# Hybrid decoder block on eight cores: smaller, differently paced loads of the down projection's weights

## The chip, the cores and the metric

The kernel runs on the 8 cores of one Trainium2 chip. Each core owns 64 of the 512 sequence rows and reads all of the layer's weights from HBM itself; no core waits for another. The metric is the device time in microseconds of the slowest core. TensorE (PE) multiplies, VectorE (DVE) and ScalarE (ACT) do the elementwise work, GpSimd (POOL) builds masks at the start, and SyncE (SP) issues every DMA.

## The reference, cut to what matters

```
for l in range(DEPTH):                                   # DEPTH = 1, D_MODEL = 1024, D_FF = 2816, SEQ = 512
    h = rms_norm(x, attn_norm[l])
    x = x + hybrid_mixer(h, cos, sin, w_in[l], ..., w_out[l])
    h = rms_norm(x, ffn_norm[l])
    x = x + swiglu(h, w_ffn_gate[l], w_ffn_up[l], w_ffn_down[l])

def swiglu(h, w_gate, w_up, w_down):
    return (jax.nn.silu(h @ w_gate) * (h @ w_up)) @ w_down
```

All is float32. The change concerns the last product alone: a (64 rows of a core) x 2816 times w_down, 2816 x 1024, which is 11.0 MB of weights.

## The kernel before

**Weights.** The host lays all weights out as one stream, in the order of use. `PANELS` lists the panels: name, number of k-steps (128 rows of the weight each), columns per k-step, and how many k-steps go into one transfer. From it the lines 98 to 114 make `CHUNKS`, one DMA each. A transfer lies in HBM so that each of the 128 partitions gets one contiguous run: 4 k-steps of 512 float32 columns are 8 KB per partition and 1 MB in all. MB and KB are powers of two here (a MB is 1.049 million bytes); GB/s are decimal, as in the profile.

**Down projection.** It is two panels, `down0` and `down1`, each 22 k-steps of 512 columns (256 KB a k-step): first one half of the output's columns over all of k, then the other. Before, `down0` comes as five transfers of 1 MB and one of 512 KB, and `down1` as four of 1 MB, two of 512 KB and two of 256 KB, the last ones being the last bytes of the stream.

**Slots.** A transfer lands in a slot of 8 KB per partition. There are 13 slots and 9 more that come free as earlier tiles die. `PLACE` gives each transfer its slot and the transfer whose use by PE frees it.

**Pacing.** SP runs one list of DMAs in order (lines 403 to 412): it waits on `pe_steps` until the slot is free (line 407), then, from the panel `out` on, for the landing of an earlier transfer (line 410), then issues (line 412). `PACED_BY` holds which: the transfers between that one and the one to be issued add up to at least `AHEAD` = 2 MB, so that 2.0 to 2.75 MB of issued weights can still be on their way when a new transfer is issued. A transfer has landed when all 16 DMA engines have raised its semaphore; each engine carries 8 of the 128 partitions.

**Use.** `pair_panel` (lines 998 to 1011) waits for a transfer at its first k-step and does two matmuls per k-step, on two halves of the array (lines 1009 and 1010). After `down0` DVE adds 256 columns to the residual `x_ab` (line 942) and SP stores them (line 419); after `down1` the same for the other 256 columns, which ends the kernel. Ahead of the two panels stand the gate and up panels `fg0` to `fu2`.

Of the kernel before, what the change touches and what calls it, by code (L numbers as in the profile page):

```python
# [30 lines left out]
P = 128  # L31
# [14 lines left out]
FK = F // P  # L46
# [12 lines left out]
PANELS = [("kga", K, KGA_W, 4, 2), ("kb", K, 512, 4, 2), ("q", K, 1024, 0, 2), ("gate0", K, 1024, 0, 2),  # L59
          ("kva", K, 2 * P, 2, 8), ("rqg", K, 768, 0, 2), ("vg", K, 512, 4, 4), ("gate1", K, 1024, 0, 2),  # L60
          ("gate2", K, 1024, 0, 2), ("br0", 4, 1024, 0, 2), ("vb", K, 512, 4, 4),
          ("br2", 4, 1024, 0, 2), ("br1", 4, 1024, 0, 2),
          ("out", K, 1024, 0, 2)]
FW = [512, 512, FH - 1024]
for _i, _w in enumerate(FW):
    PANELS += [(f"fg{_i}", K, 2 * _w, 0, 2), (f"fu{_i}", K, 2 * _w, 0, 2)]
PANELS += [("down0", FK, 512, 0, 4), ("down1", FK, 512, 0, (4, 4, 4, 4, 2, 2, 1, 1))]

CHUNK = 8192

# [22 lines left out]
AT = {}  # L93
# [39 lines left out]
    PLACE.append((_s, _uses[_s], _dep))  # L133

AHEAD = 2 * P * CHUNK
PACED_FROM = AT["out", 0][0]
PACED_BY = {}
for _i in range(PACED_FROM, len(CHUNKS)):
    _j, _bytes = _i - 1, 0
    while _bytes < AHEAD:  # L140
        _bytes += P * CHUNKS[_j][1] * 4
        _j -= 1
    PACED_BY[_i] = _j
# [1298 lines left out]
```

## Time and profile before

| what | us |
|---|---|
| device time, median of 3 runs | 238.65 (238.23 to 238.87) |
| device time of the profiled execution | 238.23 |
| span of its slowest core (core 6) | 236.7 |
| spans of the eight cores | 234.6 to 236.7 |
| core 6: PE busy | 224.2 (95%) |
| core 6: first issue of down weights | 192.24 |
| core 6: last matmul starts | 233.71 |

The span is the time from the first to the last instruction on a core; 1.5 us lie outside it. Times in the rows are us from the start of the span of core 6, the slowest. The granted TensorE clock is 1.00 on that core throughout, the higher of its two levels (2.4 GHz).

### The profile page before, as it was taken

What the parts mean: (1) busy time and instruction counts of PE and PEld (TensorE: products, weight loads), DVE (VectorE), ACT (ScalarE), POOL (GpSimd) and SP (SyncE); (2) the same over time, 40 slices, a digit from 0 to 9 for tenths busy, and PEclk for the clock granted to TensorE, in tenths of its full rate; (3) what the DMA queues carried; (4) which work ended last, traced back from release to release, by engine and by line L of the source; (5) the groups of instructions that cost most, each with busy time, mean ns of one, the idle gap of its engine ahead of it and who ended that gap; (6) DMA issues with size and microseconds to landing.
All of it is one profiled execution on the core that took longest, in us unless ns stands there. A gap on an engine that the chain in (4) does not pass through costs nothing.

```text
span 236.7 us, 4131 instructions; the slowest of 8 cores (234.6 to 236.7 us)
## 1 busy us (share of the span) xinstructions
PE 224.2 (95%) x1417; PEld 140.8 (59%) x1417; DVE 101.4 (43%) x273; ACT 69.8 (29%) x137; POOL 10.9 (5%) x36
## 2 busy tenths in 40 slices
PE   7599999999999999998999999999999999999665
PEld 7599888533948888433536888646433333455442
DVE  2488896557799974157542221041313021210000
ACT  4478520727674241576121220400101010000000
POOL 6730000000000000000000000000000000000000
PEclk9999999999999999999999999999999999999999
DMA  5999999999999999999999999999999999999991
GB/s 159 250 323 357 325 343 336 345 344 348 331 336 320 318 324 341 350 338 346 336 346 329 345 342 339 338 332 341 332 328 325 334 341 346 327 323 339 328 335 60
DMA packets 12693, 76.35 MB, mean 323 GB/s; under 512 B 1408, under 2 KB 1792, under 8 KB 5504
## 3 DMA queue, kind: packets, MB, share of 16 engines
q1 hardware_dynamic: 12672, 76.08, 96.0%
q8 instruction: 12, 0.20, 0.3%
q14 instruction: 9, 0.07, 0.1%
HBM read 75.81 MB, written 0.26 MB: 321 GB/s over the span
## 4 chain that ended last, share of the span: by engine, by line
DMA 57%; PE 39%; issue 1%; SPq 1%; ACT 0%; DVE 0%; DVEq 0%; ACTq 0%
DMA ring<-in_weights 54%; PE PS L963 26%; PE PS L1009 10%; DMA x_all<-in_x_T 3%; PE PS L1082 1%; PE PS L1097 1%; SPq L412 0%; PE PS L1051 0%; PE PS L1010 0%; PE PS L1071 0%; PE PS L1039 0%; PE PS L1106 0%; PE PS L1038 0%; ACT whi L494 0%; DVE x_ab L942 0%
## 5 line engine op out<-in xcount | busy, mean ns | idle before, releaser
L1010 PE MATMUL PS<-ring,hO 128*64 128x512 f32 (+1 forms) x176 | 73.1, 567 | 0.0
L1009 PE MATMUL PS<-ring,hO 128*64 128x512 f32 (+1 forms) x176 | 73.1, 567 | 0.0
L1009 PEld LDWEIGHTS PS<-ring,hO 128*64 128x64 f32 x176 | 23.1, 137 | 40.7 <-issue 40.5
L963 PE MATMUL PS<-whi,hT_h 128*128 128x512 f32 (+2 forms) x144 | 39.1, 366 | 2.4 <-ACT whi L494 2.4
L963 PE MATMUL PS<-ring_lo,hT_h 128*128 128x512 f32 (+2 forms) x144 | 37.5, 355 | 0.0
L963 PE MATMUL PS<-whi,hT_l 128*128 128x512 f32 (+2 forms) x144 | 37.5, 355 | 0.0
L494 ACT ACTIVATE whi<-ring 128x512 fp32r<-128x512 f32 (+2 forms) x40 | 20.6, 541 | 32.3 <-PE PS L963 23.8
L963 PEld LDWEIGHTS PS<-whi,hT_h 128*128 128x128 f32 x144 | 24.6, 189 | 7.2 <-issue 4.2
L675 DVE TENSOR_TENSOR ring_lo<-ring,whi 128x512 fp32r<-128x512 f32 (+2 forms) x40 | 22.3, 589 | 13.3 <-ACT whi L494 12.5
L963 PEld LDWEIGHTS PS<-ring_lo,hT_h 128*128 128x128 f32 x144 | 25.3, 188 | 3.9
L963 PEld LDWEIGHTS PS<-whi,hT_l 128*128 128x128 f32 x144 | 25.4, 188 | 3.8
L1009 PE MATMUL PS<-ring,aT 128*64 128x256 f32 x88 | 20.3, 381 | 4.9 <-DMA ring<-in_weights 4.9
L1010 PEld LDWEIGHTS PS<-ring,hO 128*64 128x64 f32 x176 | 23.1, 137 | 0.0
L1010 PE MATMUL PS<-ring,aT 128*64 128x256 f32 x88 | 20.5, 383 | 0.0
L1009 PEld LDWEIGHTS PS<-ring,aT 128*64 128x64 f32 x88 | 11.4, 137 | 12.1 <-issue 7.9
L1010 PEld LDWEIGHTS PS<-ring,aT 128*64 128x64 f32 x88 | 11.4, 137 | 0.0
L630 ACT ACTIVATE th<-PS,rr 128x512 f32<-128x512 f32 (+1 forms) x3 | 2.0, 651 | 31.8 <-PE PS L1010 22.3
L942 DVE TENSOR_TENSOR x_ab<-x_ab,PS 128x256 f32<-128x256 f32 x2 | 0.8, 421 | 20.6 <-PE PS L1010 20.6
L742 DVE SCALAR_TENSOR_TENSOR hT_l<-x_all,hT_h 128x512 fp32r<-128x512 f32 x8 | 6.3, 791 | 7.4 <-ACT hT_h L504 7.4
L937 DVE COPY aT<-PS 128x256 f32<-128x256 f32 (+1 forms) x6 | 2.1, 397 | 15.0 <-PE PS L1267 15.0
L504 ACT ACTIVATE hT_h<-x_all 128x512 fp32r<-128x512 f32 x8 | 5.7, 716 | 6.7 <-DMA x_all<-in_x_T 5.3
L1021 PE MATMUL PS<-ring,mT 128*64 128x256 f32 x32 | 7.6, 384 | 0.0
(271 smaller groups left out, 242.4 us busy)
## 6 DMA issues: line engine op xcount, KB each, us to landing
ring<-in_weights SPq DMA_DIRECT2D x56, 1024.0 KB, 11.0
ring<-in_weights SPq DMA_DIRECT2D x12, 768.0 KB, 10.1
ring<-in_weights SPq DMA_DIRECT2D x7, 512.0 KB, 11.7
ring<-in_weights SPq DMA_DIRECT2D x4, 272.0 KB, 8.1
x_all<-in_x_T SPq DMA_DIRECT2D x2, 512.0 KB, 7.3
x_all<-in_x_T SPq DMA_DIRECT2D x1, 768.0 KB, 10.7
ring<-in_weights SPq DMA_DIRECT2D x2, 256.0 KB, 6.6
x_all<-in_x_head SPq DMA_DIRECT2D x1, 264.0 KB, 3.2
```

The lines of the kernel that those rows point to most:

```text
L494: A(whi[n % HI_RING][:, 0:w], slot_of(name, k, 0, w), ACT.Copy).then_inc(hi_done, 1)
L504: A(hT_h[:, k, :], xT[:, k, :], ACT.Copy, scale=gcol[:, k:k + 1]).then_inc(hT_hi, 1)
L630: A(th[:, 0:FW[g]], PS[:, BANK[f"fg{g}"], 0:FW[g]], ACT.Tanh, scale=rr[:, 7:8]).then_inc(f_tanh, 1)
L675: V.tensor_tensor(lo_of(name, k, w), slot_of(name, k, 0, w), whi[n % HI_RING][:, 0:w].bitcast(F32), ALU.subtract).then_inc(lo_done, 1)
L742: V.scalar_tensor_tensor(hT_l[:, k, :], xT[:, k, :], gcol[:, k:k + 1], hT_h[:, k, :].bitcast(F32), ALU.mult, ALU.subtract).then_inc(hT_lo, 1)
L937: last = V.tensor_copy(aT[:, 11 * h + 4 * g:11 * h + 4 * g + n, :], PS[:, 2 + g % 2, 0:w] .rearrange("p (k h n) -> p k h n", h=2, n=OWN)[: ...
L963: return mm(PS[:, KV_BANK[name][j], c0:c0 + w], (hT_l if part == 1 else hT_h)[:, k, rows], weights_, start=k == 0 and part == 0 and not (s ...
L1009: mm(PS[0:OWN, BANK[name], 0:a], lhs, slot_of(name, k, 0, a), start=k == 0, stop=k == kt - 1)
L1010: mm(PS[OWN:P, BANK[name], 0:a], lhs, slot_of(name, k, a, w), start=k == 0, stop=k == kt - 1).then_inc(pe_steps, 1)
L1021: last = mm(PS[OWN:P, bank, 0:256], lhs, slot_of(name, k, 512 + 256 * n, 768 + 256 * n), start=k == 0, stop=k == kt - 1)
L1082: mm(PS[:, 2 + t // 2, (t % 2) * GK:(t % 2 + 1) * GK], m[:, :], rows, start=n == 0, stop=n == len(parts) - 1)
L1097: last = tr(PS[:, 2 + i % 2, t * P:(t + 1) * P], kb[:, t, 2 * i:2 * i + 2, :] .rearrange("p h d -> p (h d)"), ident[:, :])
```

## The change

Both panels of the down projection are cut into transfers of 2 k-steps (512 KB); the last four k-steps of `down1` come as one transfer each (256 KB). The 14 transfers of the stage become 24. For them a second bound, `AHEAD_DOWN` = 1.5 MB, takes the place of `AHEAD` in the loop that fills `PACED_BY`: 1.5 to 2.0 MB can still be on their way when one is issued. The bytes, their order in the stream, the matmuls and their order stay as they are. Every later line number grows by one.

```
 FW = [512, 512, FH - 1024]
 for _i, _w in enumerate(FW):
     PANELS += [(f"fg{_i}", K, 2 * _w, 0, 2), (f"fu{_i}", K, 2 * _w, 0, 2)]
-PANELS += [("down0", FK, 512, 0, 4), ("down1", FK, 512, 0, (4, 4, 4, 4, 2, 2, 1, 1))]
+PANELS += [("down0", FK, 512, 0, 2), ("down1", FK, 512, 0, (2, 2, 2, 2, 2, 2, 2, 2, 2, 1, 1, 1, 1))]
 
...
 AHEAD = 2 * P * CHUNK
+AHEAD_DOWN = 3 * P * CHUNK // 2
 PACED_FROM = AT["out", 0][0]
 PACED_BY = {}
 for _i in range(PACED_FROM, len(CHUNKS)):
     _j, _bytes = _i - 1, 0
-    while _bytes < AHEAD:
+    while _bytes < (AHEAD if _i < AT["down0", 0][0] else AHEAD_DOWN):
         _bytes += P * CHUNKS[_j][1] * 4
         _j -= 1
     PACED_BY[_i] = _j
```

On SP, where the last transfer of `fu2` and the first ones of `down0` are issued, this stands before. `ring3` is the tile of slot 3, 128x1536 and 128x2048 are partitions by float32 elements, and `w_landed0` is the landing of what was loaded into slot 0.

```order
L412 DMA ring3_46<-in_weights 128x1536 [waits pe_steps,w_landed14]
L412 DMA ring15_58<-in_weights 128x2048 [waits pe_steps,w_landed0]
L412 DMA ring16_59<-in_weights 128x2048 [waits pe_steps,w_landed1]
L412 DMA ring4_47<-in_weights 128x2048 [waits pe_steps,w_landed3]
L412 DMA ring5_48<-in_weights 128x2048 [waits pe_steps,w_landed15]
L412 DMA ring6_49<-in_weights 128x2048 [waits pe_steps,w_landed16]
```

And this at the same place in the changed kernel:

```order
L413 DMA ring3_46<-in_weights 128x1536 [waits pe_steps,w_landed14]
L413 DMA ring15_58<-in_weights 128x1024 [waits pe_steps,w_landed1]
L413 DMA ring16_59<-in_weights 128x1024 [waits pe_steps,w_landed1]
L413 DMA ring4_47<-in_weights 128x1024 [waits pe_steps,w_landed2]
L413 DMA ring5_48<-in_weights 128x1024 [waits pe_steps,w_landed3]
L413 DMA ring6_49<-in_weights 128x1024 [waits pe_steps,w_landed15]
```

The first down transfer now waits for slot 1, the second transfer of `fu2`, and no longer for slot 0, the first one; each row moves half as many elements.

On PE, at the end of the program, the last six k-steps of `down1` before (`aT` is the transposed hidden row tile):

```order
L1009 MATMUL PS<-ring20_63,aT_98 64x256 [waits w_landed20]
L1010 MATMUL PS<-ring20_63,aT_98 64x256
L1009 MATMUL PS<-ring20_63,aT_98 64x256
L1010 MATMUL PS<-ring20_63,aT_98 64x256
L1009 MATMUL PS<-ring9_52,aT_98 64x256 [waits w_landed9]
L1010 MATMUL PS<-ring9_52,aT_98 64x256
L1009 MATMUL PS<-ring9_52,aT_98 64x256
L1010 MATMUL PS<-ring9_52,aT_98 64x256
L1009 MATMUL PS<-ring10_53,aT_98 64x256 [waits w_landed10]
L1010 MATMUL PS<-ring10_53,aT_98 64x256
L1009 MATMUL PS<-ring21_64,aT_98 64x256 [waits w_landed21]
L1010 MATMUL PS<-ring21_64,aT_98 64x256
```

And the last six in the changed kernel:

```order
L1010 MATMUL PS<-ring1_44,aT_98 64x256 [waits w_landed1]
L1011 MATMUL PS<-ring1_44,aT_98 64x256
L1010 MATMUL PS<-ring1_44,aT_98 64x256
L1011 MATMUL PS<-ring1_44,aT_98 64x256
L1010 MATMUL PS<-ring2_45,aT_98 64x256 [waits w_landed2]
L1011 MATMUL PS<-ring2_45,aT_98 64x256
L1010 MATMUL PS<-ring3_46,aT_98 64x256 [waits w_landed3]
L1011 MATMUL PS<-ring3_46,aT_98 64x256
L1010 MATMUL PS<-ring15_58,aT_98 64x256 [waits w_landed15]
L1011 MATMUL PS<-ring15_58,aT_98 64x256
L1010 MATMUL PS<-ring16_59,aT_98 64x256 [waits w_landed16]
L1011 MATMUL PS<-ring16_59,aT_98 64x256
```

The matmuls are the same; the k-steps 18 and 19 now wait for their own transfers, where they shared one.

## Rows read from the trace of the kernel before

**Rows 1.** All cores: span and mean granted TensorE clock.

```profile
core 3: 234.6 us, clock 1.000
...
core 6: 236.7 us, clock 1.000
...
die 0 (median of its cores): 235.6 us, clock 0.996
die 1 (median of its cores): 236.2 us, clock 1.000
```

**Rows 2.** The page's 40 slices: DMA busy share in tenths, and rate.

```profile
DMA  5999999999999999999999999999999999999991
GB/s 159 250 323 357 325 343 336 345 344 348 331 336 320 318 324 341 350 338 346 336 346 329 345 342 339 338 332 341 332 328 325 334 341 346 327 323 339 328 335 60
```

**Rows 3.** The chain that ended last: start, length, what.

```profile
212.05 10.51 DMA ring<-in_weights
...
223.11 8.89 DMA ring<-in_weights
...
234.20 0.42 DVE x_ab L942
```

**Rows 4.** Who waited for whom, 192 to 227 (SP) and 192 on (PE).

```profile
SPq L410 <- DMA ring<-in_weights: 30.3, 11, 4.8
```

```profile
PE PS L1009 <- DMA ring<-in_weights: 4.9, 5, 1.5
```

**Rows 5.** Timeline: start, length, instruction; SP's queue early, PE and SP at the end.

```profile
7.35 1.97 SPq L412 DMA_DIRECT2D ring<-in_weights  x3
```

```profile
232.14 0.40 PE L1009 MATMUL PS<-ring,aT 128*64 128x256 f32 x1 [0.22 <-DMA ring<-in_weights]
...
232.59 0.38 PE L1009 MATMUL PS<-ring,aT 128*64 128x256 f32 x1
...
233.46 0.38 PE L1009 MATMUL PS<-ring,aT 128*64 128x256 f32 x1
...
233.71 0.38 PE L1010 MATMUL PS<-ring,aT 128*64 128x256 f32 x1
```

```profile
234.70 0.34 SPq L419 DMA_DIRECT2D out<-x_ab  x1
```

**Rows 6.** By stretch: length, busy of PE, PEld, DVE, ACT, POOL, clock, DMA share, GB/s.

```profile
15.00:23.00 8.00, 8.00 (x61) 7.69 (x60) 6.65 (x16) 7.13 (x15) 0.00 (x0) 1.00 1.03 343
23.00:39.00 16.00, 16.00 (x79) 13.41 (x78) 12.59 (x32) 5.13 (x10) 0.00 (x0) 1.00 1.00 339
39.00:99.00 60.00, 60.00 (x322) 39.78 (x320) 41.68 (x96) 29.85 (x51) 0.00 (x0) 1.00 0.99 334
...
192.00:216.00 24.00, 24.00 (x163) 11.61 (x161) 3.20 (x7) 0.58 (x1) 0.00 (x0) 1.00 1.00 334
216.00:231.00 15.00, 10.36 (x92) 6.67 (x88) 0.42 (x1) 0.00 (x0) 0.00 (x0) 1.00 0.98 332
```

**Rows 7.** The last transfer of the stream: when issued, us to landing.

```profile
L412 SPq DMA_DIRECT2D ring<-in_weights x1: 328/328/328, 226.5 to 226.5; - x1
...
DMA to landing us min/median/max: 6.7/6.7/6.7
```

**Rows 8.** By stretch, columns as in rows 6, in steps of 1 us near the end.

```profile
220.00:221.00 1.00, 1.00 (x14) 0.79 (x11) 0.00 (x0) 0.00 (x0) 0.00 (x0) 1.00 0.95 303
...
223.00:224.00 1.00, 1.00 (x12) 0.80 (x10) 0.00 (x0) 0.00 (x0) 0.00 (x0) 1.00 0.85 303
...
230.00:231.00 1.00, 1.00 (x12) 0.69 (x10) 0.00 (x0) 0.00 (x0) 0.00 (x0) 1.00 0.89 326
231.00:232.00 1.00, 0.92 (x10) 0.38 (x5) 0.00 (x0) 0.00 (x0) 0.00 (x0) 1.00 0.32 117
232.00:233.00 1.00, 0.86 (x8) 0.74 (x10) 0.00 (x0) 0.00 (x0) 0.00 (x0) 1.00 0.17 54
233.00:234.00 1.00, 1.00 (x11) 0.44 (x6) 0.00 (x0) 0.00 (x0) 0.00 (x0) 1.00 0.01 5
```

**Rows 9.** The last of the four early transfers of 512 KB: issue, us to landing.

```profile
L412 SPq DMA_DIRECT2D ring<-in_weights x2: 537/574/612, 8.1 to 8.8; - x2
...
DMA to landing us min/median/max: 13.6/14.1/14.5
```

**Rows 10.** The page's DMA issues: count, KB each, median us to landing.

```profile
x_all<-in_x_head SPq DMA_DIRECT2D x1, 264.0 KB, 3.2
```

More of the change, by code:

```diff
@@ L66 @@
     PANELS += [(f"fg{_i}", K, 2 * _w, 0, 2), (f"fu{_i}", K, 2 * _w, 0, 2)]
-PANELS += [("down0", FK, 512, 0, 4), ("down1", FK, 512, 0, (4, 4, 4, 4, 2, 2, 1, 1))]
+PANELS += [("down0", FK, 512, 0, 2), ("down1", FK, 512, 0, (2, 2, 2, 2, 2, 2, 2, 2, 2, 1, 1, 1, 1))]
 CHUNK = 8192
@@ L135 @@
 AHEAD = 2 * P * CHUNK
+AHEAD_DOWN = 3 * P * CHUNK // 2
 PACED_FROM = AT["out", 0][0]
@@ L139 @@
     _j, _bytes = _i - 1, 0
-    while _bytes < AHEAD:
+    while _bytes < (AHEAD if _i < AT["down0", 0][0] else AHEAD_DOWN):
         _bytes += P * CHUNKS[_j][1] * 4
```

## Prediction

> **What bounds the kernel now.** I read the spans of all cores first: the eight cores end within 2.1 us of each other, the two dies within 0.6 us, and the clock is full [rows 1]. So there is one program to explain, on core 6. The 40 slices come next. The DMA engines are busy at 90% or more from the second slice to the last but one, and from the third slice on they move 318 to 357 GB/s, whatever is being computed [rows 2]. The page calls PE busy for 95% of the span, but the chain that ended last is, in the last 60 us, a chain of weight transfers, one waiting for the landing of another [rows 3], and in the stage that the change touches the only waits are SP's and PE's for landings: SP idles 30.3 us at the pacing wait in 11 waits and never for a slot, PE idles 4.9 us in 5 waits [rows 4]. A k-step of the down projection takes PE 0.44 us (three of them from 232.14 to 233.46 [rows 5]); its 256 KB take 262144 / 334e3 = 0.78 us to arrive [rows 6]. PE is nearly twice as fast as the data. The kernel ends when the weights have arrived, plus a short tail.
>
> The tail: the last transfer is issued at 226.5 and lands 6.7 us later, at 233.2 [rows 7]. The one with the k-steps 18 and 19 lands at 223.11 + 8.89 = 232.00 [rows 3]. PE starts these at 232.14, and the last k-step at 233.46 [rows 5]. The residual add follows at 234.20 [rows 3], the store at 234.70 [rows 5], and the span ends at 236.7. From the last landing to the end it is 3.5 us.
>
> One more thing has to be seen in the stretches of 1 us. Up to 231 nearly all DMA engines work (0.89 in the last full one), then the share is 0.32, 0.17 and 0.01 [rows 8]. In engines that is 5, then 3. So most engines have done their share of the stream by 231.0 to 231.2, and a few trail them by about 2.1 us; a transfer counts as landed only when the last engine has delivered.
>
> **The change, part by part.**
>
> *More issues on SP: 0.* 24 transfers in place of 14. Three issues in a row took 1.97 us, 0.66 each, the dearest case [rows 5]; the 10 more would take 6.6 us of SP, out of the 30.3 us that it idles in this stage [rows 4]. Behind them in SP's list stand the two stores; the first has long ceased to matter, the second waits for DVE. If SP's idleness were gone, the cost would be the whole 6.6 us, but that is far off.
>
> *More waits on PE: 0.* Ten more, each at a k-step where PE is ahead of the data anyway. Slots are no new wait either: the new ones reach back to transfers of `fg2`, `fu2` and the first two of `down0`, which PE has long used by then.
>
> *Smaller transfers, hence 4 KB instead of 8 KB per partition: 0, with bounds of -0.9 and +0.9.* The trace has four transfers of 512 KB, early on: issued from 5.9 to 8.8, the last of them lands 14.5 us later, at 23.3 [rows 9], and the stretch 15 to 23, in which most of them arrive, shows 343 GB/s, against 339 and 334 in stretches of 1 MB and 768 KB ones [rows 6]. The stage is 11534336 bytes, 34.5 us at 334 GB/s; 343 would give 33.6, the gain of 0.9. I take nothing, since the rate moves by as much among stretches with equal transfers [rows 2], and give the loss the same size.
>
> The Trainium skill has a rule against this edit: in "DMA: Bandwidth & Descriptors", section "Rules for kernel authors", it asks for 1 MiB or more per DMA for full bandwidth. The stretch with 512 KB transfers does not bear it out for a queue that is kept full; what it would give here is in the rivals.
>
> *The end of the stream: -0.1.* Now k-step 18 and the three behind it (1.3 us of PE, from 232.14 to 233.46 [rows 5]) start at one landing, so that the last k-step begins at 233.46 although its data were there at 233.2. With the k-steps 18 to 21 in four transfers, PE waits for the last alone; 0.14 us after its landing, as at 232.00 to 232.14, is 233.34. That is 0.1 us.
>
> *A thinner queue: -0.1, with bounds of -1.7 and +1.8.* This is the part that can count. When SP's pacing wait ends, the trailing engine has 2 MB of issued work ahead before and 1.5 MB after; at 334 GB/s these last 6.3 and 4.7 us. A leading engine, 2.1 us further on, has 4.2 and 2.6 us left. How long does new work take to reach an engine? The load of 264 KB on an empty queue took 3.2 us to land [rows 10], of which 270336 / 334e3 = 0.8 us is transport; so 2.4 us are latency. Before, 4.2 is well over 2.4. After, 2.6 is just over it. So the leading engines will stand at the edge of running dry, and the trailing ones (4.7 against 2.4) never will. As the trailing ones set every landing, an idle leader costs nothing by itself. If the bound is the supply behind the engines, a leader's pause even gives the trailing ones more. The best case is that all 16 end together: the work left at 231.0 is 0.32 + 0.17 + 0.01 = 0.50 us of 16 engines, which ends at 231.5 instead of 233.2, a gain of 1.7. The worst is that the pauses hit the trailing engines too: the DMA share has stretches of 0.95 in this stage [rows 8], and 5% of the 36 us from 195 to 231 are 1.8 us. With the lead limited to 4.7 - 2.4 = 2.3 us and already at 2.1, little moves: I take a gain of 0.1.
>
> The Trainium skill states the ground for the good case: "HBM Reference", section "Specifications (TRN2)", gives two cores that stream from one HBM domain about 358 GB/s each, below what one core's engines can move. The trace is near that, 331 to 343 GB/s at a share of 1.00.
>
> **Sum.** 0 + 0 + 0 - 0.1 - 0.1 = -0.2 us on the profiled execution, 238.23 (span 236.7 and 1.5 around it), so 238.0; against the median of the runs, 238.65, which lies 0.4 above that execution, it is 238.4.
>
> **The rivals.**
>
> *A. The trailing engines catch up.* The shallow queue holds the leaders back for all of the stage, what they don't draw goes to the trailing ones, and the last landing moves by 0.8 to the full 1.7 us. For it: the supply seems shared, as the rate is the same in all stages [rows 2]. Against it: the part of the stream that isn't paced at all (39 to 99) and the paced one (192 to 216) both run at 334 GB/s [rows 6], and the lead that 1.5 MB allows is about what there is. Price: -1.3, so 237.3.
>
> *B. The queue runs dry: slower.* The DMA engines themselves stand idle, from about 195 us on, at each of the 24 issues, because the latency of 2.4 us isn't covered for enough of the engines. Price: 5% of 36 us, 1.8 us, so 240.4; a single stretch at 0.85 [rows 8], were it the rule after every one of the 10 added issues, would give 10 x 0.15 = 1.5. It decides as soon as most engines lead the slowest one by over 2.3 us, as a landing then comes too late for them. For it: the margin (2.6 against 2.4) is hardly one. Against it: only the trailing engines count at the end.
>
> The Trainium skill would put a price on each transfer here ("DMA: Bandwidth & Descriptors", "Anatomy of one DMA": about 2.0 us fixed and then 436 GB/s); taken as serial, ten more would be 20 us, which no overlap of transfers in this trace allows, and as an estimate of the latency to be covered it is near the 2.4 us of the row.
>
> *C. The change does nothing that counts.* PE's earlier starts are hidden behind the data, the pacing is hidden in the queue, and the engines' spread at the end stays. That is 238.65 and falls within the forecast's case.
>
> **How the numbers follow.** Forecast (with C), a change of at most 0.3%, which is about what a measurement of this kernel can tell from no change, 0.7 us: 0.53. A: 0.27, and 0.03 of the like from a better rate with 4 KB rows, together 0.30 faster. B: 0.17. So 0.30 faster, 0.53 within 0.3%, 0.17 slower. The range reaches to the middle of A, 237.1, and to 239.8 in B, leaving out A's full gain and the upper half of B, about 0.15 in all.
>
> **What would show it.** The DMA share of 1 us stretches between 196 and 231: still 0.95 to 1.03 in the forecast, 0.90 or less again and again in B. The rate there: 330 to 340 GB/s. The shares after the stream's bulk is done: 0.32 and 0.17 again in the forecast, one steep drop in A. Landings: a transfer of 512 KB issued with 1.5 MB ahead should land after about 2 MB / 334 GB/s, 6.3 us. SP's waits of this stage should be shorter and about 20 in number, with none for a slot. PE's waits should become about twenty short ones with about the same sum. The last k-step should begin 0.14 us after the last landing. The prediction is wrong if the end of the stream, not the tail behind it, moves by more than 0.7 us in either direction, above all if the share dips, which my estimate of the latency excludes only narrowly.

## The result: slower by 0.4%

| | before | changed |
|---|---|---|
| device time, median of 10 runs each | 238.51 us (238.12 to 239.16) | 239.72 us (238.91 to 242.64) |
| ratio to before | 1 | 1.0044, 95% interval 1.0029 to 1.0059 |
| span of the slowest core, profiled execution | 236.7 | 237.7 |
| mean of the eight cores' spans | 235.8 | 236.9 |

The ratio stands for 1.05 us; here and below, ratios leave out executions that lie over 1.5% above the fastest of the same kernel or in which the cores of one die ran at a lower clock, of which the changed kernel had two here, at 242.6 us. In both, one core alone ended at about 241 us and the others by 238.7; no trace of them was kept, and their cause is open. The profiled execution of the changed kernel took 239.29 us.

All times in the rows below are from the start of the core's own span. First the spans and mean granted clocks of the changed kernel, against [rows 1]:

```profile
core 0: 237.5 us, clock 0.993
core 1: 237.3 us, clock 1.000
core 2: 235.7 us, clock 0.998
core 3: 237.3 us, clock 0.986
core 4: 237.7 us, clock 0.992
core 5: 236.6 us, clock 0.998
core 6: 236.6 us, clock 0.991
core 7: 236.3 us, clock 0.991
```

Six of the eight cores end later than before, by 0.3 to 2.7 us, and two 0.1 and 0.3 us earlier, so it is nothing that befell one of them. Now the changed kernel's slowest core, 4, in the stretches of [rows 6] that hold the down projection, columns as there:

```profile
180.00:192.00 12.00, 12.00 (x58) 4.06 (x56) 2.58 (x5) 0.69 (x1) 0.00 (x0) 1.00 1.00 342
192.00:216.00 24.00, 24.00 (x163) 11.61 (x161) 3.20 (x7) 0.58 (x1) 0.00 (x0) 1.00 0.99 314
216.00:231.00 15.00, 10.74 (x90) 6.17 (x88) 0.42 (x1) 0.00 (x0) 0.00 (x0) 0.98 1.01 333
```

Up to 192 the rate is as it was: from 120 to 180 us the eight cores move 336.9 GB/s on average before and 336.8 after. From 192 to 216 it is 314 GB/s in place of 334, and here is the first surprise: at a DMA share of 0.99. The engines are as busy on average and carry less. One core says little, since a core's rate moves by 10 GB/s; so take the same 29 us on all eight. Before (the last number of each row is GB/s, the one ahead of it the share), cores 1 and 6:

```profile
200.00:229.00 29.00, 27.24 (x218) 15.62 (x216) 2.88 (x7) 0.58 (x1) 0.00 (x0) 1.00 0.99 337
...
200.00:229.00 29.00, 24.45 (x192) 13.82 (x187) 2.88 (x7) 0.58 (x1) 0.00 (x0) 1.00 0.98 329
```

The eight are 328, 337, 335, 336, 335, 329, 329 and 339: mean 333.5. After, cores 0 and 6:

```profile
200.00:229.00 29.00, 27.11 (x209) 14.83 (x207) 2.99 (x8) 0.58 (x1) 0.00 (x0) 1.00 0.99 319
...
200.00:229.00 29.00, 27.43 (x213) 14.96 (x211) 2.87 (x7) 0.58 (x1) 0.00 (x0) 1.00 1.01 313
```

The eight are 319, 319, 320, 318, 317, 321, 313 and 323: mean 318.8, and no core of the one kernel reaches the range of the other. The data of 29 us at 333.5 GB/s take 30.3 us at 318.8: 1.3 us more, which is enough for the whole loss.

The mean of 0.99 hides some unrest. In stretches of 1 us from 196 to 229 on all eight cores (264 of them), the share is 0.90 or less 37 times before and 51 times after, and 0.85 or less 10 and 22 times. It isn't capped at 1 either: core 2 reads 1.63 in one such stretch after the change and 0.57 in the next. So a mean of 0.99 does not show that no engine ever stood idle.

The end of the stream, [rows 8], after: cores 0 and 4, for core 4 with the clock (third number from the right) at 0.50.

```profile
231.00:232.00 1.00, 0.83 (x9) 0.57 (x8) 0.00 (x0) 0.00 (x0) 0.00 (x0) 1.00 1.01 375
232.00:233.00 1.00, 0.90 (x10) 0.42 (x8) 0.00 (x0) 0.00 (x0) 0.00 (x0) 1.00 1.05 397
233.00:234.00 1.00, 1.00 (x8) 0.27 (x6) 0.00 (x0) 0.00 (x0) 0.00 (x0) 1.00 0.46 160
234.00:235.00 1.00, 0.76 (x6) 0.23 (x4) 0.13 (x1) 0.00 (x0) 0.00 (x0) 1.00 0.00 0
```

```profile
231.00:232.00 1.00, 1.00 (x6) 0.68 (x8) 0.00 (x0) 0.00 (x0) 0.00 (x0) 0.50 0.88 321
232.00:233.00 1.00, 1.00 (x6) 0.54 (x5) 0.00 (x0) 0.00 (x0) 0.00 (x0) 0.50 0.27 102
```

On core 0 the share goes from 1.05 to 0.46 to nothing, where before it trailed off over 0.32 and 0.17. The engines were pulled together, as rival A had it, but not towards an earlier end. From 231 to 232 the share was 0.01 to 0.33 on the eight cores before, and is 0.33 to 1.11 now. The traces also record when each of the 16 engines reports its part of a transfer. Over the transfers that land from 200 to 229 us, on all cores, the last engine reports 3.0 us after the first on average before (2.1 to 4.0), and 1.8 us after.

The last landing of weights, on cores 0 to 7, was at 232.5, 232.0, 232.6, 231.2, 232.6, 232.8, 233.2 and 232.4 before, mean 232.4; it is at 234.0, 233.7, 232.3, 233.0, 233.3, 233.2, 233.3 and 232.9 after, mean 233.2. So 0.8 us of the 1.0 us by which the mean span grew lie in the stream, and the rest behind it.

The waits of the stage on core 4, SP's from 192 to 228 and PE's from 192 on, against [rows 4]:

```profile
SPq L411 <- DMA ring<-in_weights: 26.7, 21, 4.2
```

```profile
PE PS L1010 <- DMA ring<-in_weights: 4.3, 6, 1.8
```

SP waits 21 times for landings and never for a slot. PE's wait hasn't grown; it comes in 6 waits, where the prediction had about twenty.

Last, PE at the end of core 4 (start, length), against [rows 5]:

```profile
230.88 0.66 PE L1010 MATMUL PS<-ring,aT 128*64 128x256 f32 x1 [1.77 <-DMA ring<-in_weights]
...
231.75 0.63 PE L1010 MATMUL PS<-ring,aT 128*64 128x256 f32 x1
...
234.46 0.38 PE L1010 MATMUL PS<-ring,aT 128*64 128x256 f32 x1
...
234.68 0.38 PE L1010 MATMUL PS<-ring,aT 128*64 128x256 f32 x1
```

The transfer it waits for at 230.88 came late, 8.0 us after its issue at 222.8, and PE had been idle for 1.8 us. The k-step from 230.88 takes 0.87 us, to 231.75, twice the 0.44 of before: the granted clock was at the lower level, 1.2 GHz. The last transfer of this core landed at 226.7 + 6.6 = 233.3:

```profile
L413 SPq DMA_DIRECT2D ring<-in_weights x1: 330/330/330, 226.7 to 226.7; - x1
...
DMA to landing us min/median/max: 6.6/6.6/6.6
```

That is when it landed before on the slowest core, 6 (and 0.7 us later than on core 4 itself); but the last k-step begins at 234.46, over 1.1 us after its data. From the last landing to the end it is 4.4 us here, against 3.5. On core 0, at full clock, the last landing was at 234.0 and the last k-step began at 234.11. Of the eight cores only 3 and 4, the two with a low clock here, have such a tail, 4.3 and 4.4 us; the others have 3.3 to 3.6, where all had 3.3 to 3.5 before.

### The profile page after: what moved, and what is told of

Its sections match the earlier page's. It is cut to its first block, busy times and chain, and to the rows that moved or that the text cites. A ratio compares the mean times of both kernels' runs of the same rounds, so it can differ in the third digit from the quotient of the medians.

```text
span 237.7 us, 4170 instructions; the slowest of 8 cores (235.7 to 237.7 us)
## 1 busy us (share of the span) xinstructions
PE 225.4 (95%) x1416; PEld 140.7 (59%) x1417; DVE 101.5 (43%) x273; ACT 69.8 (29%) x137; POOL 10.9 (5%) x36
## 4 chain that ended last, share of the span: by engine, by line
DMA 57%; PE 40%; issue 1%; SPq 0%; ACT 0%; DVE 0%; DVEq 0%; ACTq 0%
DMA ring<-in_weights 54%; PE PS L964 26%; PE PS L1010 11%; DMA x_all<-in_x_T 3%; PE PS L1083 1%; PE PS L1098 1%; PE PS L1052 0%; PE PS L1011 0%; PE PS L1072 0%; PE PS L1039 0%; PE PS L1107 0%; PE PS L1040 0%; SPq L413 0%; DVE x_ab L943 0%; ACT whi L495 0%
## 5 line engine op out<-in xcount | busy, mean ns | idle before, releaser
L1010 PE MATMUL PS<-ring,aT 128*64 128x256 f32 x88 | 21.9, 400 | 4.3 <-DMA ring<-in_weights 4.3
L1011 PE MATMUL PS<-ring,aT 128*64 128x256 f32 x88 | 22.1, 402 | 0.0
L1010 PEld LDWEIGHTS PS<-ring,aT 128*64 128x64 f32 x88 | 12.0, 144 | 12.8 <-issue 8.6
L1011 PEld LDWEIGHTS PS<-ring,aT 128*64 128x64 f32 x88 | 12.0, 144 | 0.0
```

The source lines that it names most:

```text
L1010: mm(PS[0:OWN, BANK[name], 0:a], lhs, slot_of(name, k, 0, a), start=k == 0, stop=k == kt - 1)
L1011: mm(PS[OWN:P, BANK[name], 0:a], lhs, slot_of(name, k, a, w), start=k == 0, stop=k == kt - 1).then_inc(pe_steps, 1)
```

## The experiments

The runs went to several chips, of different speed; they are named here by their numbers. Each ratio is against the kernel before on the same chip. Rates are means over the eight cores of one profiled execution, from 200 to 229 us. They aren't free of the chip either: in the untouched stretch from 120 to 180 us they are 335 to 338 GB/s on chips 4, 2 and 12, but 327 to 331 on chips 0 and 7. So is the loss itself: the changed kernel gave ratios of 1.0044, 1.0082 and 1.0097 on three chips.

Two theories at the start. **Q**: the queue of 1.5 MB is too thin. **S**: the smaller transfers cost the time, by their rows of 4 KB or by their number. Beside them **C**: a part is the clock of TensorE at the end.

**Each half of the change alone** (both on chip 4). The pieces, with the old bound:

```
-AHEAD_DOWN = 3 * P * CHUNK // 2
+AHEAD_DOWN = 2 * P * CHUNK
```

> The pieces of 512 KB and 256 KB of the changed kernel, with the old bound of 2 MB for the pacing. Theory Q (the thinner queue costs the time): the loss is gone, 238.4 to 238.7, and the DMA rate from 192 to 216 is back from 314 to 334 GB/s. Theory S (the smaller transfers cost it, by their 4 KB rows or by their number): the time stays near the changed kernel's, 239.3 to 239.8, and the rate stays at 314 to 320 GB/s at a DMA share of 0.99 to 1.00.

Measured: ratio 1.0012, interval 0.9999 to 1.0026. Rate 329.4 GB/s.

And the bound, with the old pieces (against the changed kernel):

```
-PANELS += [("down0", FK, 512, 0, 2), ("down1", FK, 512, 0, (2, 2, 2, 2, 2, 2, 2, 2, 2, 1, 1, 1, 1))]
+PANELS += [("down0", FK, 512, 0, 4), ("down1", FK, 512, 0, (4, 4, 4, 4, 2, 2, 1, 1))]
```

> The old pieces of 1 MB for the down projection, paced at 1.5 MB. Theory Q: as slow as the changed kernel or slower, 239.3 to 240, with shares below 0.97. Theory S: as before, 238.4 to 238.7. In both the last landing should trail the median engine less than the 2.3 us of before if it was the pacing that pulled the engines together.

Measured: ratio 1.0026, interval 1.0008 to 1.0043. Rate 325.1 GB/s, at shares of 0.98 to 1.00. Neither theory had it all: 0.6 us with the bound, 0.3 us with the pieces (whose interval still holds zero), 0.9 us together where the whole change has 1.05, on another chip. Theory Q had expected shares below 0.97, and that missed. The pacing does pull the engines together: the last engine reports 2.2 us after the median one in the kernel before, 1.3 with the bound alone, 1.8 with the pieces alone, 1.1 with both.

**How deep the queue must be.** On chip 2, the changed kernel with `AHEAD_DOWN = P * CHUNK`, 1 MB:

> The changed kernel with the bound of the down transfers at 1 MB in place of 1.5 MB. Theory Q (the queue is too thin): each step down costs more than the last; 2 MB gave a ratio of 1.0012, 1.5 MB 1.0044, so 1 MB should be at 1.015 or more, over 242 us, with a DMA share clearly under 0.95 from 200 to 229 and a rate under 300 GB/s. If the number of transfers is what counts, it stays at 1.0044, near 239.6.

Measured: ratio 1.0278, interval 1.0256 to 1.0301, nearly twice the loss that I had set as the least. Rate 276.3 GB/s, and now the share falls too. Two of its cores, 4 and 7:

```profile
200.00:229.00 29.00, 24.70 (x179) 13.60 (x177) 2.88 (x7) 0.58 (x1) 0.00 (x0) 0.95 0.94 265
...
200.00:229.00 29.00, 24.25 (x181) 12.58 (x175) 2.88 (x7) 0.58 (x1) 0.00 (x0) 1.00 0.86 275
```

With `AHEAD_DOWN = 3 * P * CHUNK`, 3 MB, on the same chip:

> The same pieces with the bound at 3 MB. Theory Q: 2 MB was already enough or nearly so, and this gives 238.4 to 238.7, ratio 0.999 to 1.001. Theory S, for the part that is left at 2 MB (1.0012): the pieces keep costing 0.3 us however deep the queue is, 238.8, ratio 1.001 to 1.003.

Measured: ratio 1.0026, interval 1.0007 to 1.0045. Rate 331.3 GB/s. The deeper queue doesn't take back the part of the pieces. That matters, since smaller pieces also thin the queue somewhat: right after an issue, 2 MB and a piece of 1 MB are on their way before, 2 MB and a piece of 512 KB with the pieces alone.

The old pieces with the bound at 1 MB, so that rows and transfers stay large, on chip 7:

> The old pieces of 1 MB with the bound at 1 MB (1.0 to 1.5 MB are on their way at an issue), as a second dose of the pacing alone; 1.5 MB gave 1.0026. Theory Q, that the pacing costs through engines that run dry: clearly slower, ratio 1.010 to 1.025, a DMA share under 0.97 from 200 to 229 and a rate under 315 GB/s, with rows of 8 KB throughout. If the pacing was harmless and only the small pieces made the bound of 1 MB cost 1.028: 1.002 to 1.005.

Measured: ratio 1.0236, interval 1.0160 to 1.0312, from three executions. Rate 282.8 GB/s at a mean share of 0.905. Core 3 and core 5:

```profile
200.00:229.00 29.00, 24.06 (x171) 13.01 (x167) 2.98 (x8) 0.58 (x1) 0.00 (x0) 0.94 0.88 266
...
200.00:229.00 29.00, 23.96 (x171) 12.95 (x169) 3.16 (x8) 0.58 (x1) 0.00 (x0) 0.94 0.85 270
```

This settles that a thin queue costs time by itself: with rows of 8 KB and 14 transfers, against the kernel before with its 2 MB, the bound alone costs 0.3% at 1.5 MB (chip 4) and 2.4% at 1 MB (chip 7, where the whole change costs 1.0%). The two sizes come from different chips; their order does not hang on that.

In which way the rate falls is best seen on chip 2, where three runs differ in nothing of the stream but the bound (the one at 1.5 MB is the run with light matmuls below). With 3, 1.5 and 1 MB the rate is 331.3, 318.9 and 276.3 GB/s, the mean share 1.00, 1.00 and 0.91, and the rate per busy share 332, 320 and 305. So at 1.5 MB only the second number has fallen, and at 1 MB both have. The changed kernel of the result section agrees, 333.5 / 0.990 = 337 before and 318.8 / 0.994 = 321 after.

And the old pieces with 3 MB, in search of something faster than both, on chip 0:

> The old pieces of 1 MB with the bound for the down stage at 3 MB: the candidate for the fastest version. If a queue of 2 MB still costs a little, 0.2 to 0.5 us faster than before, ratio 0.998 to 0.999. If 2 MB is enough, 0.999 to 1.001. Then the change went to the wrong side, and there was nothing to gain on the other.

Measured: ratio 0.9995, interval 0.9944 to 1.0047, on a chip with a wide spread. Rate 334.5 GB/s, close to the 333.5 of before. The interval would hide a gain or a loss of half a per cent, more than all that 1.5 MB cost.

**What the pieces cost.** Rows of 4 KB in transfers of 1 MB. My first attempt only wrote the access pattern as two rows:

```
-                src = bass.AP(weights.tensor, first, [[cols, P], [1, cols]])
-                sp_.dma_start(ring[s][:, 0:cols], src).then_inc(w_landed[s], 16)
+                if i >= AT["down0", 0][0] and cols > 1024:
+                    src = bass.AP(weights.tensor, first, [[cols, P], [1024, cols // 1024], [1, 1024]])
+                    sp_.dma_start(ring[s][:, 0:cols].rearrange("p (a b) -> p a b", b=1024), src).then_inc(w_landed[s], 16)
```

> The kernel before, with each down transfer of 1 MB described as two rows of 4 KB per partition in place of one of 8 KB; transfers, landings and pacing as before. If the 4 KB rows are what costs (a part of theory S), the rate from 192 to 216 falls to 314 to 320 GB/s and the time rises by about 0.8 us to 239.3. If only the number of transfers counts, or theory Q holds, it stays at 238.5. Should the page count as many packets under 8 KB as for the kernel before, the rows were merged and the run says nothing.

Measured: ratio 1.0002, interval 0.9979 to 1.0025, and the page's packet count was that of the kernel before, to the packet:

```profile
DMA packets 12693, 76.35 MB, mean 323 GB/s; under 512 B 1408, under 2 KB 1792, under 8 KB 5504
```

The rows had been merged, so it says nothing on rows. It is a repeat of the kernel before on chip 4, and useful as that: its rate is 335.8 GB/s, against which the pieces alone (329.4) and the bound alone (325.1) on the same chip lose 2 and 3%. The second attempt, on chip 2, lays the weights out in HBM so that they can't be merged (`[[1024, P], [P * 1024, 2], [1, 1024]]` as the source of a 1 MB transfer, and the host's stream in blocks of two k-steps):

> The kernel before, with the weights of each down transfer of 1 MB laid out in HBM as two blocks of 512 KB, so that one transfer reads two rows of 4 KB per partition that can't be merged (the page should count some 8000 packets under 8 KB in place of 5504). Transfers, landings and pacing are as before. If 4 KB rows cost time by themselves: 238.8 or more and a rate of 330 GB/s or less from 200 to 229, where the kernel before has 329 to 340 by core. If not: 238.4 to 238.5, and what the smaller pieces cost lies in their number or their landing.

Measured: ratio 1.0007, interval 0.9993 to 1.0021, rate 331.4 GB/s. The rows were 4 KB now:

```profile
DMA packets 13845, 76.35 MB, mean 321 GB/s; under 512 B 1408, under 2 KB 1792, under 8 KB 7808
```

Rates of 331.4 here, and of 329.4 and 331.3 in the two runs with 512 KB pieces, against 333.5 to 335.8 in three runs with 8 KB rows, all point to a loss of 1 to 2%, 0.3 to 0.6 us of this stage, if the chips are set aside; the timed ratios give 0.2 us for the rows alone and 0.3 for the pieces, and neither excludes zero.

All of the down projection in 44 transfers of 256 KB, rows of 2 KB, bound 2 MB, on chip 0:

```
+PANELS += [("down0", FK, 512, 0, 1), ("down1", FK, 512, 0, 1)]
```

> All of the down projection in transfers of 256 KB, 44 of them, at the old bound of 2 MB. 24 transfers at that bound gave 1.0012 [0.9999, 1.0026] against 14. If each transfer more costs time, 30 more give three times that, 1.003 to 1.005, 0.8 to 1.2 us. If the number is free while the queue is deep enough, 1.000 to 1.002. Below 2 KB per partition the rows get shorter too, so that a loss would be by the pieces as such, not by their number alone.

Measured: ratio 1.0056, interval 1.0012 to 1.0100. In its profile cores 2 and 3 ran at a clock of 0.81 and are left out; the other six move 309 GB/s on average, at shares of 0.97 to 1.01, where the run with 1 MB pieces and 3 MB ahead moved 334.5 on the same chip. Core 5:

```profile
200.00:229.00 29.00, 26.91 (x193) 12.66 (x191) 2.87 (x7) 0.58 (x1) 0.00 (x0) 1.00 1.01 317
```

So pieces of 256 KB do cost, with the queue held at 2 MB. That they cost more than pieces of 512 KB rests on the rates, from different chips; the intervals of the two ratios overlap. Rows of 2 KB, the number of transfers and the smaller amount right after an issue were not parted.

**The clock at the end.** Keep PE busy between the k-steps, in the changed kernel. First, on chip 4, two full-array matmuls behind each k-step from 4 to 20 of `down1`:

```
+                    if name == "down1" and 4 <= k < kt - 1:
+                        for _ in range(2):
+                            mm(PS[:, 7, 0:P], ones[:, :], ones[:, :], start=True, stop=True)
```

> The changed kernel with two more matmuls of 128 columns into an unused bank behind each k-step of the second down panel from k-step 4 to 20, 0.22 us each time, which still leaves a k-step under the 0.78 us that its data take. Theory C (a part of the loss is the clock of TensorE, which stood at 0.5 from 230.3 to 233.7 on core 4 and made its tail 4.4 us where it is 3.4 elsewhere): no core shows a low clock from 200 us on, tails are 3.4 to 3.5 us on all cores, and the time falls by 0.3 to 0.6 us to 238.8 to 239.1. If the clock is by the way, it stays at 239.3 to 239.7.

Measured: ratio 1.0406, interval 1.0382 to 1.0429. I had counted on 0.22 us for the two together; they are dearer:

```profile
222.57 0.71 PE L1015 MATMUL PS<-ones 128*128 128x128 f32 x4
223.21 0.43 PE L1010 MATMUL PS<-ring,aT 128*64 128x256 f32 x1
...
223.79 0.71 PE L1015 MATMUL PS<-ones 128*128 128x128 f32 x4
224.44 0.43 PE L1010 MATMUL PS<-ring,aT 128*64 128x256 f32 x1
```

A k-step now takes 1.23 us (223.21 to 224.44), over the 0.78 that its data take, and PE is the bound. The run says nothing on what the clock costs. Then, on chip 2, a lighter pair, in the form of the matmuls around it:

```
+                    if name == "down1" and k < kt - 2:
+                        mm(PS[0:OWN, 7, 0:P], ones[:, 0:OWN], ones[:, :], start=True, stop=True)
+                        mm(PS[OWN:P, 7, 0:P], ones[:, 0:OWN], ones[:, :], start=True, stop=True)
```

> The changed kernel with one pair of matmuls more, 64 columns of weights and 128 of data each, behind each k-step of the second down panel up to k-step 19, 0.2 us each time. The two full-array matmuls per k-step of the run before took 0.8 us and made PE the bound. Theory C (the low clock of TensorE makes a part of the loss): no low clock from 220 us on, every core's tail from last landing to end is 3.4 to 3.6 us, and the time falls by 0.1 to 0.5 us, to 239.1 to 239.5. If the clock is by the way: 239.6 as for the changed kernel.

Measured: ratio 1.0097, interval 1.0061 to 1.0133, slower than the changed kernel in the result section, though not than on chips 0 and 7. The clock was full on all cores from 216 to 235, but PE on the slowest core had hardly an idle moment left (29.00 of 29.00 us busy from 200 to 229), and the pairs ran into the last k-steps. So the same with `k < 16`, which leaves the last six alone, and the changed kernel beside it, on chip 0:

> The changed kernel once more, as the yardstick for the three beside it. Ratio 1.003 to 1.006; tails of 3.4 us, and of 4.2 or more on cores whose clock is low at the end.

> The changed kernel with the light pair of matmuls only behind k-steps 0 to 15 of the second down panel, so that the last six k-steps run at 0.43 us each, as without it. Theory C (the low clock at the end costs a part): no low clock from 220 us on and no tail over 3.6 us; the median is 0.2 to 0.5 us under that of the changed kernel beside it. If the clock matters little to the slowest core: the same within 0.2 us. If the run is slower than the changed kernel, the extra work itself is in the way, and the run says nothing on the clock.

Measured: 1.0082 (1.0020 to 1.0143) for the changed kernel, 1.0069 (1.0021 to 1.0118) with the pairs. And again, on chip 7:

> The changed kernel as the yardstick once more, since the chip before had a wide spread. Ratio 1.003 to 1.006.

> The changed kernel with the light pair of matmuls behind k-steps 0 to 15 of the second down panel. Its profile had no low clock from 120 us on, where the changed kernel's had four such stretches on four cores; the times could not tell them apart. Theory C: 0.2 to 0.5 us under the changed kernel beside it. If the clock matters little to the slowest core, within 0.2 us of it; if slower, the extra matmuls cost something themselves.

Measured: 1.0097 (1.0067 to 1.0126) and 1.0051 (1.0013 to 1.0089). And a third time, with the pairs also in the kernel before:

> The kernel before with the light pair of matmuls behind k-steps 0 to 15 of the second down panel: the candidate for a version that beats both. If the kernel before loses something now and then to a low clock in its last stage too: ratio 0.997 to 0.999. If not: 0.999 to 1.001. If the extra matmuls cost something: above 1.001.

> The changed kernel, yardstick for the run beside it; ratio 1.003 to 1.010, as the chips so far gave 1.0044, 1.0082 and 1.0097.

> The changed kernel with the light pair of matmuls behind k-steps 0 to 15. Theory C: again below its neighbour, as on the last two chips (1.0069 against 1.0082, 1.0051 against 1.0097), by 0.2 to 1.0 us. If the two are equal within 0.2 us, or this one is slower, the clock's share in the loss isn't shown.

These three, on chip 12, gave no ratios; too few executions could be compared. Those that can are two of the kernel before, 238.0 and 238.4 us, and two of it with the pairs, 239.3 and 239.4; one of the changed kernel, 240.4, and three of it with the pairs, 240.1 to 241.7. Few as they are, none leans to a gain by the pairs.

What the profiles show is plain: with the light pairs, no core's clock is under 1.00 from 216 to 235, in any of the three profiles of the changed kernel that have ratios (24 cores). In the changed kernel's own, two of eight cores are (3 and 4), then four of eight, then two of eight. With the pieces alone, the bound alone or the bound at 3 MB none was; with the pieces and 1 MB, on chip 2, six were. Core 2 of the runs on chip 7, without and with the pairs:

```profile
216.00:235.00 19.00, 14.47 (x106) 8.59 (x104) 0.42 (x1) 0.00 (x0) 0.00 (x0) 0.91 0.98 307
```

```profile
216.00:235.00 19.00, 16.07 (x172) 11.99 (x170) 0.42 (x1) 0.00 (x0) 0.00 (x0) 1.00 0.98 314
```

What it means for the time isn't shown. On chips 0 and 7 the ratios lean to a gain, 0.1 and 0.5%, with overlapping intervals, and on chip 12 the times lean the other way. With a busy PE the kernel is still slower than before, by intervals that leave out 1, so the clock isn't all of the loss. That it is the smaller part follows from the landings of the two profiled executions, 0.8 of 1.0 us, and not from these runs.

## Why the prediction was wrong, point by point

The direction was missed: I gave 238.4 and no measurable change; it is 1.05 us slower. That the median, 239.72, still lies under the upper end of the range, 239.8, is owed to the width of that range and not to the reasoning. The time was rival B's kind, at 0.6 of its price of 1.8 us; I had given a slower kernel 0.17.

*The bound of the kernel*: right. The stream of weights sets the end, PE and SP have slack, and the loss was found in the stream.

*More issues, more waits, slots: 0*: right. SP still waits 26.7 us for landings, never for a slot, and PE's waits sum to 4.3 us. That they would be about twenty was wrong; they are 6. A transfer of 512 KB lands 6.1 us after its issue (median on core 4), as the 6.3 of the forecast.

*A thinner queue: -0.1, bounds -1.7 and +1.8*: the step that failed. Measured from the pacing alone, the term is +0.6 us. The working had the leading engines with 2.6 us of work left against a latency of 2.4 and said that this was enough, and that an idle leader costs nothing, since the trailing engine with 4.7 us in its queue sets every landing. Both halves were wrong. The margin of 0.2 us was a difference of two numbers each rounded and each from one place: the spread from the end of the stream on one core, the latency from one load on an empty queue at the start. In the stage itself the first engine is 3.0 us ahead of the last on average, not 2.1; by the same working that leaves it 4.7 - 3.0 = 1.7 us of work, less than the 2.4. And the trailing engines did not keep their pace: the last landing came 0.8 us later. The runs showed a curve in its place (0.3% at 1.5 MB and 2.4% at 1 MB, on two chips), and showed that the mean share gives no warning: at 1.5 MB it stays at 0.99, and the rate falls. My test for rival B, shares of 0.90 or less again and again, could hardly have told the two apart at this dose: such stretches were there before, 37 of 264, and are 51 of 264 now.

*Smaller transfers: 0, bounds -0.9 and +0.9*: the value was too low by about 0.3 us, within the bounds, if the run with the pieces alone is taken at its middle. The row I took it from, 343 GB/s in the stretch from 15 to 23, was one core's 8 us, with many MB queued behind; the same stretch reads 323 on the changed kernel's slowest core, where nothing in it had been changed. That is the noise of such a row, and it is as large as the effect in question.

The rule of the Trainium skill that I set against it ("DMA: Bandwidth & Descriptors", "Rules for kernel authors": 1 MiB or more per DMA) pointed the right way, and I set it aside on that row. The measurements agree in direction: 329 to 331 GB/s with 512 KB, 309 with 256 KB, 333 to 336 with 1 MB, the queue being 2 MB or deeper. They are far milder than that page's cost for a single DMA by itself ("Anatomy of one DMA"), which it gives for transfers issued from GpSimd; these are issued from SP.

*The end of the stream: -0.1*: the mechanism was right, where the clock is full. On core 0 the last k-step begins 0.1 us after its landing, as forecast. Its worth is under what the runs can tell, and on two of the eight cores the low clock took back more.

*Rival A*: the engines were pulled together, by the pacing, as it said. The engines end together, within about a microsecond on core 0. Its price did not: they met near the trailing ones' time and beyond it.

*What I had not thought of*: that a PE which runs out of data in the last microseconds may also lose its clock. On cores 3 and 4 of the profiled execution this put about 0.9 us behind the last landing. Core 4 was the slowest core by that; without it, it would have been core 0 at 237.5, 0.2 us earlier. So in this execution it is 0.2 of the 1.0 us.

## What to carry to other kernels

Where one stream of DMA is the bound, pace it with more in flight than the latency asks for on paper: here 1.5 MB cost 0.3% and 1 MB 2.4% against 2 MB, and 3 MB showed no gain, within 0.5%. Look for the loss in the rate over all cores, not in the mean busy share, which stays at 0.99 while the engines already carry 4% less. And a margin of 0.2 us between two estimates is no margin: it should have gone into the chances, not into the sign.

## What the runs showed of the hardware that was not expected

A DMA engine's busy share isn't a measure of its rate: on chip 2, with the same pieces, 332, 320 and 305 GB/s per full share with 3, 1.5 and 1 MB ahead. Single packets show it too: in the packet records of these traces a packet of 4 KB takes 196, 203 and 214 ns on average, while the median stays at 159 ns, so it is some of the packets that take longer. Why they do when less is queued was not tried, and stays open.

An access pattern that splits a contiguous row into two changed nothing in the transfers: the packet count was the same, 12693.

Two full-array matmuls with 128 columns between half-array ones made a k-step of 0.44 us one of 1.23, so they added 0.8 us; a pair of half-array ones of the same columns added 0.2.

The granted clock fell in the last stage, to the lower level, in stretches where PE worked in short bursts between waits. Before the fall on core 4 PE had done one transfer's k-steps every 1.3 to 1.8 us, and then stood idle for 1.8; a 0.2 us pair behind each k-step was enough to keep it at 1.00 on all 24 cores named above. The kernel before had one such stretch too, on core 2 at 223 us, where PE had the slack to hide it:

```profile
223.00:226.00 3.00, 3.00 (x18) 2.14 (x16) 0.00 (x0) 0.00 (x0) 0.00 (x0) 0.51 0.99 336
```
